# Products of a sample's eight tokens on a strip of the array, in rounds of samples

## The chip, the core and the metric

One core of a Trainium2 chip runs the whole step. The metric is device time in microseconds (us), from one launch. TensorE does the matrix products, VectorE (DVE), ScalarE (ACT) and GpSimd (POOL) the elementwise work, and SyncE (SP) issues nearly all DMAs.

## The reference

A decoder of two layers takes 272 prompt tokens (16 learned ones and 256) and 8 samples of 8 tokens. Layer 0 mixes tokens with a matrix memory of 4 heads, layer 1 with causal pooling; a gated MLP follows each. The part that matters here, for one head and one sample with its old state C (256 x 512), n and m:

```python
num = w_inter[..., None] * jnp.einsum('bhtk,bhkv->bhtv', q, C) + jnp.einsum('bhts,bhsv->bhtv', s, v)
...
h = num / jnp.maximum(jnp.abs(den), jnp.exp(-m_t))[..., None]
...
wk = w_k[..., None] * k
C_new = decay_prev[..., None, None] * C + jnp.einsum('bhsk,bhsv->bhkv', wk, v)
```

Each of the 8 samples has 4 such states of 512 KB. All are read, used by the sample's 8 tokens, updated and written back, in fp32.

## The kernel before

All 336 tokens stand in three blocks of 128, 128 and 80. The last block holds 16 prompt tokens and then the 64 of the samples, 8 rows each: sample b has rows 16 + 8b to 23 + 8b. Every engine runs its own written-out program, with semaphores between them. For each of the 4 heads (the function `head` of each engine): the projections q, k, v and the output gate (gemms of weight chunks, which ScalarE and VectorE split into a high and a low fp32r part), the prompt's scores and numerators, then the samples, then the prompt's state, the transposes of h, and the output projection, whose chunks run in four gemms. Two MLPs with the pooling layer between them follow.

The samples' part of a head, which the change rewrites, is a loop over b on TensorE (L556 to L575):

- two fp32 products (L559) of the 80 rows' queries with the two halves of C, from buffer `Cr[b % 4]`. `qm` holds zeros in the rows of other samples, so all 80 rows are computed and added to one numerator bank, `num2`, in which the prompt's part for these rows already stands (L552 to L554).
- two times three fp32r products (L572 to L574) of the sample's weighted keys `wkb` with the values. Rows of other samples are zero in `wkb`, so all 80 rows are contracted. Keys and values are in high and low parts: ScalarE makes `vh` (L841) and `wkbh` (L846), VectorE `vl` (L1137), GpSimd `wkb` (L1405) and `wkbl` (L1407). The products go to two of four banks `SB`.

VectorE then does `Cr = Cr * decay + bank` for both halves (`new_states`, L1157) and raises `c_updated`. SP (L336 to L341) waits for it, stores the buffer (L338) and, one sample later, loads the state of sample b + 4 into a buffer whose store has landed (`c_load`, L317). States 0 to 3 are loaded earlier, between weight chunks. After the last numerators (`num_ready`) ScalarE sums squares (L857), VectorE scales h (L1169), and TensorE goes on with the prompt's state (L583).

A `pe.matmul` of fp32 operands shows as two weight loads and two MATMUL records in the trace, one of fp32r as one of each. The array's strips that a product uses follow from its operands' partitions and sizes: up to 32 rows or columns give a strip of 32 at their place, more than 64 the full array.

Of the kernel before, what the change touches and what calls it, by code (L numbers as in the profile page):

```python
# [16 lines left out]
F32 = mybir.dt.float32  # L17
F32R = mybir.dt.float32r
ALU = mybir.AluOpType
# [44 lines left out]
E_FFN1 = E_POOL + 16  # L64
E_END = E_FFN1 + N_PASS * E_PASS + E_TAIL

G0 = [0, META - 2]
# [31 lines left out]
def program(nc, I, O):  # L99
    with ExitStack() as ctx:  # L100
# [50 lines left out]
        def view(at, n, parts=P):  # L151
# [18 lines left out]
        wkp = view(9280, 3 * DK).rearrange("p (s n) -> p s n", n=DK)  # L170
        wkb = view(10048, 2 * DK).rearrange("p (s n) -> p s n", n=DK)
# [3 lines left out]
        (vh, wkbh), (vl, wkbl) = (  # L175
            (a[:, 0:2].rearrange("p f t -> p (f t)")[:, 0:DV],
             a[:, 2:4].rearrange("p f t -> p (f t)")[:, 0:2 * DK].rearrange("p (s n) -> p s n", n=DK)) for a in (hh, hl))
        hf = view(0, 4 * T).rearrange("p (f t) -> p f t", t=T)
# [57 lines left out]
        c_landed = [sem(f"c_landed{s}") for s in range(4)]  # L236
        c_stored = [sem(f"c_stored{s}") for s in range(4)]
        wkp_ready, wkb_ready = sem("wkp_ready"), sem("wkb_ready")
        vh_ready, vl_ready, wkbh_ready, wkbl_ready = sem("vh_ready"), sem("vl_ready"), sem("wkbh_ready"), sem("wkbl_ready")
        e_zero, cnew_ready, c_updated = sem("e_zero"), sem("cnew_ready"), sem("c_updated")  # L240
# [27 lines left out]
        def _(sp):  # L268
# [42 lines left out]

            def c_load(h, b):
                if not (isinstance(h, int) and h == 0 and b < 4):

                    sp.wait_ge(c_stored[b % 4], 32 * h + 16 * (b // 4))
                src = I["state_mlstm_C"][0, b].rearrange("h (k p) v -> p (h k) v", p=P)
                sp.dma_start(Cr[:, b % 4], src[:, bass.ds(2 * h, 2), :]).then_inc(c_landed[b % 4], 16)  # L317

            def head(h, c):
                for k in range(KT // 2):  # L320
                    chunk(c, k, [(lambda r, j=j: r[:, :, j * DK:(j + 1) * DK],
                                  w_in[:, 2 * k:2 * k + 2, bass.ds(j * QK_W + h * DK, DK)]) for j in range(2)])
                for blk in range(2):
                    if blk == 1:
                        if isinstance(h, int) and h == 0:
                            sp.wait_ge(gcol_mm, 1)
                        for b in range(4):
                            c_load(h, b)
                    for k in range(KT // 2):
# [6 lines left out]
                for b in range(NB):  # L336
                    sp.wait_ge(c_updated, NB * h + b + 1)
                    sp.dma_start(dst[b].rearrange("h (k p) v -> p (h k) v", p=P)[:, bass.ds(2 * h, 2), :],  # L338
                                 Cr[:, b % 4]).then_inc(c_stored[b % 4], 16)
                    if 1 <= b <= 4:  # L340
                        c_load(h, b - 1 + 4)  # L341

# [70 lines left out]
        def _(pe):  # L413
# [72 lines left out]
            def head(h, c, e):  # L486
# [66 lines left out]
                pe.matmul(num2, PS1[:, P:T - P], vtok[:, 1, :], start=False, stop=False)  # L553
                pe.matmul(num2, PS2[0:TL, :], vtok[0:TL, 2, :], start=False, stop=False)  # L554

                for b in range(NB):  # L556
                    pe.wait_ge(c_landed[b % 4], 32 * h + 16 * (b // 4 + 1))
                    for k in range(2):
                        m_ = pe.matmul(num2, qm[:, k, b * TL:(b + 1) * TL], Cr[:, b % 4, k, :], start=False,  # L559
                                       stop=(b == NB - 1 and k == 1))  # L560
                    if b == NB - 1:
                        m_.then_inc(num_ready, 1)
                    if b == 0:
                        pe.wait_ge(vl_ready, h + 1)
                    pe.wait_ge(wkbl_ready, NB * h + b + 1)
                    if b < 2:
                        pe.wait_ge(evac, e + 12)
                    else:
                        pe.wait_ge(c_updated, NB * h + b - 1)
                    for k in range(2):  # L570
                        new, ks = SB[2 * (b % 2) + k][:, :], slice(k * P, (k + 1) * P)
                        pe.matmul(new, wkbh[0:TL, b % 2, ks], vh[0:TL, :], start=True, stop=False)  # L572
                        pe.matmul(new, wkbh[0:TL, b % 2, ks], vl[0:TL, :], start=False, stop=False)
                        m_ = pe.matmul(new, wkbl[0:TL, b % 2, ks], vh[0:TL, :], start=False, stop=True)  # L574
                    m_.then_inc(cnew_ready, 1)  # L575

# [11 lines left out]

                pe.wait_ge(c_updated, NB * h + NB)
                pe.wait_ge(hn_ready, 3 * h + 3)  # L590
# [159 lines left out]
        def _(act):  # L750
# [64 lines left out]
            def head(h, c, e):  # L815
# [21 lines left out]
                m_.then_inc(vtok_a, 1)  # L837
                his(c, 22, 23)
                act.wait_ge(vtok_a, h + 1)
                act.wait_ge(vtok_v, h + 1)  # L840
                nc.scalar.activation(vh[0:TL, :], vtok[0:TL, 2, :], ACT.Copy).then_inc(vh_ready, 1)  # L841

                def keys_high(b0, b1):
                    for b in range(b0, b1):
                        act.wait_ge(wkb_ready, NB * h + b + 1)
                        nc.scalar.activation(wkbh[0:TL, b % 2], wkb[0:TL, b % 2], ACT.Copy).then_inc(wkbh_ready, 1)  # L846

                keys_high(0, 2)
                his(c, 23, 28)
                act.wait_ge(evac, e + 12)  # L850
                nc.scalar.activation(o, o, ACT.Sigmoid).then_inc(sig_done, 1)
                sqrt_table()
                for s, (t0, n) in enumerate(TOK):
                    if s == 2:
                        keys_high(2, NB)
                    act.wait_ge(num_ready, 3 * h + s + 1)
# [152 lines left out]
        def _(dve):  # L1009
# [69 lines left out]
            def head(h, c, e):  # L1079
# [54 lines left out]
                m_.then_inc(vtok_v, 1)  # L1134
                los(c, 22, 24)
                dve.wait_ge(vh_ready, h + 1)
                V.tensor_tensor(vl[0:TL, :], vtok[0:TL, 2, :], vh[0:TL, :].bitcast(F32), ALU.subtract).then_inc(vl_ready, 1)  # L1137
                los(c, 24, 27)
                dve.wait_ge(chunk_used, c + 24)
# [12 lines left out]

                def new_states(b0, b1):
                    for b in range(b0, b1):
                        dve.wait_ge(cnew_ready, NB * h + b + 1)
                        for k in range(2):
                            m_ = V.scalar_tensor_tensor(Cr[:, b % 4, k], Cr[:, b % 4, k], WI[:, NS * b + NS - 1:NS * b + NS],  # L1157
                                                        SB[2 * (b % 2) + k][:, :], ALU.mult, ALU.add)
                        m_.then_inc(c_updated, 1)

                new_states(0, NB - 1)

# [5 lines left out]
                for s, (t0, n) in enumerate(TOK):  # L1168
                    V.tensor_scalar(hn[0:n, s], SA[s][0:n, :], stat[0:n, 7, s:s + 1], None, ALU.mult).then_inc(hn_ready, 1)  # L1169
                new_states(NB - 1, NB)  # L1170
                dve.wait_ge(ht_ready, h + 1)
# [175 lines left out]
        def _(pool):  # L1347
# [49 lines left out]
            def head(h):  # L1397
                first = isinstance(h, int)
                pool.wait_ge(pm_ready, h + 1)
                pool.wait_ge(ktok_ready, h + 1)  # L1400
                for b in range(NB):
                    if not (first and b < 2):
                        wait_apart(pool, pool_passed, cnew_ready, NB * h + b - 1)
                    col = X2 + META + NS * b + NS - 1
                    G.tensor_scalar(wkb[0:TL, b % 2], ktok[0:TL, 2], X[0:TL, col:col + 1], None, ALU.mult).then_inc(wkb_ready, 1)  # L1405
                    wait_apart(pool, pool_passed, wkbh_ready, NB * h + b + 1)
                    G.tensor_tensor(wkbl[0:TL, b % 2], wkb[0:TL, b % 2], wkbh[0:TL, b % 2].bitcast(F32),  # L1407
                                    ALU.subtract).then_inc(wkbl_ready, 1)
                    if b == 1:
                        G.tensor_scalar(wkp[:, 0], ktok[:, 0], X[:, X1 - 1:X1], None, ALU.mult)  # L1410
                        G.tensor_scalar(wkp[:, 1], ktok[:, 1], X[:, X2 - 1:X2], None, ALU.mult)
                        G.tensor_scalar(wkp[0:TL, 2], ktok[0:TL, 2], X[0:TL, X2 + META - 1:X2 + META], None,
                                        ALU.mult).then_inc(wkp_ready, 1)

# [83 lines left out]
```

## Time and profile before

| | |
|---|---|
| time, median of 3 runs (range) | 2729.91 us (2729.54 to 2730.79) |
| span of the profiled execution, first to last instruction | 2730.8 us |
| busy: PE / PEld / DVE / ACT / POOL | 2631.1 / 2523.8 / 1405.0 / 1004.8 / 222.7 us |
| mean granted TensorE clock | 0.985 |
| the four samples' parts, L559 to L574, about | 148 to 175, 315 to 341, 483 to 508, 649 to 675 us |

The page gives no time of the profiled execution beyond its span, which lies in the range of the runs. The matmul records overlap, since each ends after its successor has begun: what one costs is read from the distance between starts. Samples take some 105 us of the span in all.

### The profile page before, as it was taken

Reading aid. Unit: us, or ns where it says so; the run is one execution under the profiler, and the core shown is the slowest. Engines: PE = TensorE matmul, PEld = TensorE weight load, DVE = VectorE, ACT = ScalarE, POOL = GpSimd, SP = SyncE. Lnnn points to the kernel's source line nnn. Section 1 sums busy time; section 2 is a strip of 40 time slices with the busy share of each in tenths; the row PEclk is TensorE's granted clock in tenths of the full one; section 3 lists DMA queues with packets and bytes.
Section 4 is the critical chain, followed back from the end, with each engine's and each line's share of the span. In section 5 each row is a group of like instructions: output and inputs, shape, how many; then the busy total and the mean of one; then the engine's idle time right before and its main releaser. Section 6 shows DMA issues by size and latency. Waiting matters only on the chain. (4 is left out here: it accounts for less than half of the span.)

```text
span 2730.8 us, 44822 instructions
## 1 busy us (share of the span) xinstructions
PE 2631.1 (96%) x16761; PEld 2523.8 (92%) x16761; DVE 1405.0 (51%) x2094; ACT 1004.8 (37%) x1345; POOL 222.7 (8%) x306
## 2 busy tenths in 40 slices
PE   7999999999999999999999997599999999999998
PEld 5969789797999999999999997599999999999997
DVE  5444444444754454454445446965455454554545
ACT  4323333233443332333333336244343342333435
POOL 1110201102200000000000003610000000000002
PEclk9999999999999999999999998799999999999999
DMA  4545445454344444444444434144444444444443
GB/s 137 163 153 164 164 124 166 156 163 162 125 143 149 144 140 141 140 140 133 151 144 133 147 128 134 48 142 149 153 144 151 149 147 149 146 149 148 141 141 108
DMA packets 224748, 389.77 MB, mean 143 GB/s; under 512 B 25829, under 2 KB 53045, under 8 KB 223965
## 3 DMA queue, kind: packets, MB, share of 16 engines
q1 hardware_dynamic: 222511, 382.93, 44.0%
q10 hardware_dynamic: 2045, 4.00, 0.4%
q8 instruction: 155, 2.54, 0.4%
q14 instruction: 37, 0.30, 0.0%
HBM read 363.40 MB, written 23.43 MB: 142 GB/s over the span
## 5 line engine op out<-in xcount | busy, mean ns | idle before, releaser
L1019 DVE TENSOR_TENSOR w_lo<-w_raw,w_hi 128x1024 fp32r<-128x1024 f32 x664 | 815.9, 1235 | 1043.8 <-ACT w_hi L759 1041.5
L759 ACT ACTIVATE w_hi<-w_raw 128x1024 fp32r<-128x1024 f32 x664 | 699.0, 1058 | 1364.6 <-PE bank L419 1328.8
L417 PE MATMUL bank<-xh,w_hi 128*128 128x336 f32 (+2 forms) x3584 | 1135.6, 317 | 49.6 <-issue 23.2
L418 PE MATMUL bank<-xl,w_hi 128*128 128x336 f32 (+2 forms) x3584 | 1129.7, 315 | 0.0
L419 PE MATMUL bank<-xh,w_lo 128*128 128x336 f32 (+2 forms) x3584 | 1127.4, 315 | 0.0
L417 PEld LDWEIGHTS bank<-xh,w_hi 128*128 128x128 f32 x3584 | 676.7, 189 | 58.5 <-issue 44.9
L419 PEld LDWEIGHTS bank<-xh,w_lo 128*128 128x128 f32 x3584 | 678.5, 189 | 0.0
L418 PEld LDWEIGHTS bank<-xl,w_hi 128*128 128x128 f32 x3584 | 677.7, 189 | 0.3
L417 PE MATMUL bank<-hh,w_hi 128*128 128x336 f32 (+1 forms) x1632 | 511.7, 314 | 4.5 <-issue 4.5
L419 PE MATMUL bank<-hh,w_lo 128*128 128x336 f32 (+1 forms) x1632 | 511.4, 313 | 0.0
L418 PE MATMUL bank<-hl,w_hi 128*128 128x336 f32 (+1 forms) x1632 | 511.3, 313 | 0.0
L417 PEld LDWEIGHTS bank<-hh,w_hi 128*128 128x128 f32 x1632 | 306.9, 188 | 5.0 <-issue 5.0
L419 PEld LDWEIGHTS bank<-hh,w_lo 128*128 128x128 f32 x1632 | 307.8, 189 | 0.0
L418 PEld LDWEIGHTS bank<-hl,w_hi 128*128 128x128 f32 x1632 | 307.4, 188 | 0.0
L1429 POOL COPY area<-area 128x18 f32<-128x18 f32 x86 | 35.4, 412 | 1760.9 <-DVE area L1215 1760.9
L1038 DVE TENSOR_TENSOR x<-bank,x 128x336 f32<-128x336 f32 (+1 forms) x256 | 110.2, 492 | 68.2 <-PE bank L419 68.2
L1157 DVE SCALAR_TENSOR_TENSOR area<-area,bank 128x512 f32<-128x512 f32 x64 | 44.9, 743 | 68.6 <-PE bank L574 68.6
L1390 POOL TENSOR_TENSOR acc<-acc,area 128x336 f32<-128x336 f32 x60 | 63.1, 1051 | 25.1 <-ACT area L778 17.5
L559 PE MATMUL bank<-area 128*80 128x512 f32 x128 | 60.8, 597 | 3.1 <-DMA area<-in_state_mlstm_C 3.1
L1405 POOL TENSOR_SCALAR area<-area 80x256 f32<-80x256 f32 x32 | 29.5, 923 | 419.9 <-ACT area L829 322.5
L922 ACT ACTIVATE area<-area 128x352 f32<-128x352 f32 (+1 forms) x86 | 42.4, 493 | 57.8 <-DVE area L1223 57.8
L928 ACT ACTIVATE hh<-area 128x336 fp32r<-128x336 f32 (+1 forms) x86 | 36.5, 479 | 67.1 <-DVE area L1236 67.1
(247 smaller groups left out, 1257.4 us busy)
## 6 DMA issues: line engine op xcount, KB each, us to landing
w_raw<-in_w_up SPq DMA_DIRECT2D x640, 256.0 KB, 2.8
w_raw<-in_w_down SPq DMA_DIRECT2D x336, 256.0 KB, 3.4
w_raw<-in_w_mlstm_in SPq DMA_DIRECT2D x192, 256.0 KB, 3.1
area<-in_state_mlstm_C SPq DMA_DIRECT2D x32, 512.0 KB, 5.3
w_raw<-in_w_mlstm_out SPq DMA_DIRECT2D x64, 256.0 KB, 3.0
out_C_sample<-area SPq DMA_DIRECT2D x32, 512.0 KB, 3.0
w_raw<-in_w_up SPq DMA_DIRECT2D x64, 192.0 KB, 2.5
w_raw<-in_w_pool SPq DMA_DIRECT2D x16, 256.0 KB, 3.1
```

The lines of the kernel that those rows point to most:

```text
L417: pe.matmul(out, wh, xhk, start=first, stop=False)
L418: pe.matmul(out, wh, xlk, start=False, stop=False)
L419: return pe.matmul(out, wl, xhk, start=False, stop=last)
L559: m_ = pe.matmul(num2, qm[:, k, b * TL:(b + 1) * TL], Cr[:, b % 4, k, :], start=False, stop=(b == NB - 1 and k == 1))
L759: nc.scalar.activation(w_hi[:, s], w_raw[:, s], ACT.Copy).then_inc(hi_done, 1)
L922: nc.scalar.activation(Tt[:, t, a0:GW - 2], Tt[:, t, a0:GW - 2], ACT.Silu).then_inc(silu_ready, 1)
L928: nc.scalar.activation(hh[:, 4 * q + t, a0:], fh[:, t, a0:], ACT.Copy).then_inc(hh_ready, 1)
L1019: V.tensor_tensor(w_lo[:, s], w_raw[:, s], w_hi[:, s].bitcast(F32), ALU.subtract).then_inc(lo_done, 1)
L1038: V.tensor_tensor(x[:, 4 * n + t, c0:], banks[t][:, c0:T], x[:, 4 * n + t, c0:], ALU.add).then_inc(evac, 1)
L1157: m_ = V.scalar_tensor_tensor(Cr[:, b % 4, k], Cr[:, b % 4, k], WI[:, NS * b + NS - 1:NS * b + NS], SB[2 * (b % 2) + k][:, :], ALU.mult, A ...
L1390: m_ = G.tensor_tensor(acc[:, :], acc[:, :], sqf[:, kt % 4], ALU.add)
L1429: m_ = G.tensor_copy(last[:, q, t].rearrange("p (b s) -> p b s", s=2), E[:, t, NP - NS:].rearrange("p (b s) -> p b s", s=NS + 2)[:, :, NS:])
```

## The change

The 8 samples are put into an order, `ORDER`, and four rounds of places p in it: three places, three, one, one. Samples of one round have their 8 rows in different strips of 32 rows of the last block (rows 0 to 31, 32 to 63, 64 to 79). A numerator product now has only the strip's rows as output (128 array rows x 32 columns), a state product contracts only the strip's rows (32 array rows x 128 columns), with whole fp32 keys and values: the parts `vh`, `vl`, `wkbh`, `wkbl` go. The keys are weighted for four classes of samples rather than for each sample. In each round the numerators of all its samples are issued first, half 0 of each and then half 1, and then the state products in the same order, one bank of `SB` each, four in rotation. The prompt's part of these rows, the product with `PS2`, moves behind the last round's numerators. VectorE's updates follow the order of the products, one half of a state each. SP stores a state when its second half is updated and then loads as before, place p + 4 one place later.

```diff
+ROUNDS = ((0, 1, 2), (3, 4, 5), (6,), (7,))
+ORDER = (0, 2, 6, 1, 3, 7, 4, 5)
+CLASS = (0, 1, 0, 1, 2, 3, 0, 1)
+ITEMS = [(p, k) for r in ROUNDS for k in range(2) for p in r]
+NI = len(ITEMS)
...
+        wkb = (view(10048, 2 * DK).rearrange("p (s n) -> p s n", n=DK), view(576, 2 * DK).rearrange("p (s n) -> p s n", n=DK))
+        wsum = view(1088, 2)
...
+        def strip(b):
+
+            r0 = (META + NS * b) // 32 * 32
+            return slice(r0, min(r0 + 32, TL))
...
+                src = I["state_mlstm_C"][0, ORDER[p]].rearrange("h (k p) v -> p (h k) v", p=P)
+                sp.dma_start(Cr[:, p % 4], src[:, bass.ds(2 * h, 2), :]).then_inc(c_landed[p % 4], 16)
...
+                for p in range(NB):
+                    sp.wait_ge(c_updated, NI * h + (ITEMS.index((p, 1)) + 1))
+                    sp.dma_start(dst[ORDER[p]].rearrange("h (k p) v -> p (h k) v", p=P)[:, bass.ds(2 * h, 2), :],
+                                 Cr[:, p % 4]).then_inc(c_stored[p % 4], 16)
+                    if 1 <= p <= 4:
+                        c_load(h, p - 1 + 4)
...
-                pe.matmul(num2, PS2[0:TL, :], vtok[0:TL, 2, :], start=False, stop=False)
...
+                i = 0
+                for rnd in ROUNDS:
+                    for p in rnd:
+                        pe.wait_ge(c_landed[p % 4], 32 * h + 16 * (p // 4 + 1))
                     for k in range(2):
+                        for p in rnd:
+                            b = ORDER[p]
+                            own = strip(b)
+                            m_ = pe.matmul(SA[2][own, :], qm[:, k, b * TL + own.start:b * TL + own.stop], Cr[:, p % 4, k, :],
+                                           start=False, stop=False, skip_group_check=True)
+                    if rnd == ROUNDS[-1]:
+                        pe.matmul(num2, PS2[0:TL, :], vtok[0:TL, 2, :], start=False, stop=True).then_inc(num_ready, 1)
+                    if rnd == ROUNDS[0]:
+                        pe.wait_ge(wkb_ready, h + 1)
                         pe.wait_ge(evac, e + 12)
...
                     for k in range(2):
+                        for p in rnd:
+                            b = ORDER[p]
+                            own = strip(b)
+                            if i >= 4:
+                                pe.wait_ge(c_updated, NI * h + (i - 3))
+                            pe.matmul(SB[i % 4][:, :], wkb[CLASS[b] // 2][own, CLASS[b] % 2, k * P:(k + 1) * P],
+                                      vtok[own, 2, :], start=True, stop=True).then_inc(cnew_ready, 1)
+                            i += 1
...
-                pe.wait_ge(c_updated, NB * h + NB)
+                pe.wait_ge(c_updated, NI * h + NI)
...
-                        nc.scalar.activation(wkbh[0:TL, b % 2], wkb[0:TL, b % 2], ACT.Copy).then_inc(wkbh_ready, 1)
...
+                def new_states(i0, i1):
+                    for i in range(i0, i1):
+                        p, k = ITEMS[i]
+                        b = ORDER[p]
+                        dve.wait_ge(cnew_ready, NI * h + (i + 1))
+                        V.scalar_tensor_tensor(Cr[:, p % 4, k], Cr[:, p % 4, k], WI[:, NS * b + NS - 1:NS * b + NS],
+                                               SB[i % 4][:, :], ALU.mult, ALU.add).then_inc(c_updated, 1)
+
+                new_states(0, NI - 2)
...
+                pool.wait_ge(qm_ready, h + 1)
+                ends = X[0:TL, X2 + META + NS - 1:XW:NS]
+                G.tensor_tensor(wsum[0:TL, :], ends[:, 0:2], ends[:, 2:4], ALU.add).then_inc(wsum_done, 1)
+                wait_apart(pool, pool_passed, wsum_done, 2 * h + 1)
+                G.tensor_tensor(wsum[0:TL, :], wsum[0:TL, :], ends[:, 6:8], ALU.add).then_inc(wsum_done, 1)
+                wait_apart(pool, pool_passed, wsum_done, 2 * h + 2)
+                for n, col in enumerate((wsum[0:TL, 0:1], wsum[0:TL, 1:2], ends[:, 4:5], ends[:, 5:6])):
+                    m_ = G.tensor_scalar(wkb[n // 2][0:TL, n % 2], ktok[0:TL, 2], col, None, ALU.mult)
+                m_.then_inc(wkb_ready, 1)
```

## Rows read from the trace of the kernel before

**Rows 1.** The page: the engines' busy time, and the granted clock in 40 slices.

```profile
PE 2631.1 (96%) x16761; PEld 2523.8 (92%) x16761; DVE 1405.0 (51%) x2094; ACT 1004.8 (37%) x1345; POOL 222.7 (8%) x306
...
PEclk9999999999999999999999998799999999999999
```

**Rows 2.** Groups on PE: busy us, mean ns of one, idle before, what ended it.

```profile
L559 PE MATMUL bank<-area 128*80 128x512 f32 x128 | 60.8, 597 | 3.1 <-DMA area<-in_state_mlstm_C 3.1
```

**Rows 3.** Timeline of PE, last head: start, duration, and idle time before in brackets.

```profile
648.00 1.02 PE L554 MATMUL bank<-area 80*80 80x512 f32 x2
648.86 1.88 PE L559 MATMUL bank<-area 128*80 128x512 f32 x4
...
651.97 1.88 PE L559 MATMUL bank<-area 128*80 128x512 f32 x4
...
671.88 1.92 PE L559 MATMUL bank<-area 128*80 128x512 f32 x4
...
676.36 2.84 PE L583 MATMUL bank<-area 128*128 128x512 f32 x6 [1.16 <-DVE area L1169]
```

**Rows 4.** Timeline of DVE, third head.

```profile
486.15 1.41 DVE L1157 SCALAR_TENSOR_TENSOR area<-area,bank 128x512 f32<-128x512 f32 x2 [5.82 <-PE bank L574]
```

**Rows 5.** Timeline of SP's DMA queue, third head.

```profile
487.58 3.51 SPq L338 DMA_DIRECT2D out_C_sample<-area  x2
491.28 0.40 SPq L317 DMA_DIRECT2D area<-in_state_mlstm_C  x1
...
494.37 0.40 SPq L317 DMA_DIRECT2D area<-in_state_mlstm_C  x1
```

**Rows 6.** DMA issues, 650 to 676 us: count, KB, median us to landing.

```profile
out_C_sample<-area SPq DMA_DIRECT2D x7, 512.0 KB, 3.1
area<-in_state_mlstm_C SPq DMA_DIRECT2D x4, 512.0 KB, 4.7
```

**Rows 7.** All issues of line L317, the loads of states.

```profile
DMA to landing us min/median/max: 3.9/5.3/9.3
```

**Rows 8.** All issues of line L338, the stores of states.

```profile
DMA to landing us min/median/max: 2.7/3.0/4.4
```

**Rows 9.** Groups on POOL, ACT and DVE that make the keys' and values' parts.

```profile
L1405 POOL TENSOR_SCALAR area<-area 80x256 f32<-80x256 f32 x32 | 29.5, 923 | 419.9 <-ACT area L829 322.5 <-PE bank L574 97.4
L1407 POOL TENSOR_TENSOR hl<-area,hh 80x256 fp32r<-80x256 f32 x32 | 23.6, 737 | 158.9 <-ACT hh L846 158.9
...
L846 ACT ACTIVATE hh<-area 80x256 fp32r<-80x256 f32 x32 | 13.3, 415 | 82.3 <-POOL area L1405 82.3
...
L1137 DVE TENSOR_TENSOR hl<-area,hh 80x512 fp32r<-80x512 f32 x4 | 2.7, 676 | 0.0
```

**Rows 10.** Timeline of PE at the history transposes of an MLP (16 rows).

```profile
789.12 0.32 PE L419 MATMUL bank<-xh,w_lo 128*128 128x336 f32 x1
789.37 0.42 PE L627 MATMUL bank<-ident,area 16*128 16x16 f32 x4
```

**Rows 11.** Timeline of PE in the second MLP's first pass.

```profile
1741.00 0.62 PE L417 MATMUL bank<-xh,w_hi 128*128 128x336 f32 x1 [8.54 <-issue]
1741.41 0.48 PE L418 MATMUL bank<-xl,w_hi 128*128 128x336 f32 x1
1741.69 0.48 PE L419 MATMUL bank<-xh,w_lo 128*128 128x336 f32 x1
...
1747.01 0.32 PE L417 MATMUL bank<-xh,w_hi 128*128 128x336 f32 x1
1747.16 0.31 PE L418 MATMUL bank<-xl,w_hi 128*128 128x336 f32 x1
```

**Rows 12.** Timeline of PE some 30 us later.

```profile
1773.15 0.39 PE L417 MATMUL bank<-xh,w_hi 128*128 128x322 f32 x1 [2.31 <-issue]
...
1774.49 0.47 PE L419 MATMUL bank<-xh,w_lo 128*128 128x322 f32 x1
...
1777.71 0.32 PE L419 MATMUL bank<-xh,w_lo 128*128 128x322 f32 x1
```

More of the change, by code:

```diff
@@ L170, in program @@
         wkp = view(9280, 3 * DK).rearrange("p (s n) -> p s n", n=DK)
-        wkb = view(10048, 2 * DK).rearrange("p (s n) -> p s n", n=DK)
+        wkb = (view(10048, 2 * DK).rearrange("p (s n) -> p s n", n=DK), view(576, 2 * DK).rearrange("p (s n) -> p s n", n=DK))
+        wsum = view(1088, 2)
         Cst = view(10560, 2 * DV).rearrange("p (k n) -> p k n", n=DV)
         Cr = view(11584, 4 * 2 * DV).rearrange("p (s k n) -> p s k n", s=4, k=2)
-        (vh, wkbh), (vl, wkbl) = (
-            (a[:, 0:2].rearrange("p f t -> p (f t)")[:, 0:DV],
-             a[:, 2:4].rearrange("p f t -> p (f t)")[:, 0:2 * DK].rearrange("p (s n) -> p s n", n=DK)) for a in (hh, hl))
+        def strip(b):
+            r0 = (META + NS * b) // 32 * 32
+            return slice(r0, min(r0 + 32, TL))
         hf = view(0, 4 * T).rearrange("p (f t) -> p f t", t=T)
@@ L237, in program @@
         c_stored = [sem(f"c_stored{s}") for s in range(4)]
+        wsum_done = sem("wsum_done")
         wkp_ready, wkb_ready = sem("wkp_ready"), sem("wkb_ready")
-        vh_ready, vl_ready, wkbh_ready, wkbl_ready = sem("vh_ready"), sem("vl_ready"), sem("wkbh_ready"), sem("wkbl_ready")
         e_zero, cnew_ready, c_updated = sem("e_zero"), sem("cnew_ready"), sem("c_updated")
@@ L310, in _, with c_load @@
                          I["state_mlstm_m"].rearrange("a b h -> a (b h)").to_broadcast([P, NB * H])).then_inc(in_gate, 16)
[L312 to L317, printed above, removed]
+            def c_load(h, p):
+                if not (isinstance(h, int) and h == 0 and p < 4):
+                    sp.wait_ge(c_stored[p % 4], 32 * h + 16 * (p // 4))
+                src = I["state_mlstm_C"][0, ORDER[p]].rearrange("h (k p) v -> p (h k) v", p=P)
+                sp.dma_start(Cr[:, p % 4], src[:, bass.ds(2 * h, 2), :]).then_inc(c_landed[p % 4], 16)
             def head(h, c):
@@ L335, in head @@
                 dst = O["C_sample"][0]
[L336 to L341, printed above, removed]
+                for p in range(NB):
[4 more added lines that the diff above has]
+                        c_load(h, p - 1 + 4)
             def ffn(i, c, j, nq, nt):
@@ L553, in head @@
                 pe.matmul(num2, PS1[:, P:T - P], vtok[:, 1, :], start=False, stop=False)
-                pe.matmul(num2, PS2[0:TL, :], vtok[0:TL, 2, :], start=False, stop=False)
-                for b in range(NB):
-                    pe.wait_ge(c_landed[b % 4], 32 * h + 16 * (b // 4 + 1))
+                i = 0
+                for rnd in ROUNDS:
+                    for p in rnd:
+                        pe.wait_ge(c_landed[p % 4], 32 * h + 16 * (p // 4 + 1))
                     for k in range(2):
[L559 to L566, printed above, removed]
+                        for p in rnd:
[7 more added lines that the diff above has]
+                        pe.wait_ge(wkb_ready, h + 1)
@@ L567, in head @@
                         pe.wait_ge(evac, e + 12)
-                    else:
-                        pe.wait_ge(c_updated, NB * h + b - 1)
                     for k in range(2):
[L571 to L574, printed above, removed]
@@ L575, in head @@
-                    m_.then_inc(cnew_ready, 1)
+                        for p in rnd:
[6 more added lines that the diff above has]
+                            i += 1
@@ L837, in head @@
                 m_.then_inc(vtok_a, 1)
[L838 to L845, printed above, removed]
-                        nc.scalar.activation(wkbh[0:TL, b % 2], wkb[0:TL, b % 2], ACT.Copy).then_inc(wkbh_ready, 1)
-                keys_high(0, 2)
-                his(c, 23, 28)
+                his(c, 22, 28)
                 act.wait_ge(evac, e + 12)
@@ L853, in head @@
                 for s, (t0, n) in enumerate(TOK):
-                    if s == 2:
-                        keys_high(2, NB)
                     act.wait_ge(num_ready, 3 * h + s + 1)
@@ L1134, in head @@
                 m_.then_inc(vtok_v, 1)
[L1135 to L1138, printed above, removed]
+                los(c, 22, 27)
                 dve.wait_ge(chunk_used, c + 24)
@@ L1151, in head @@
                 step(V.tensor_tensor(stat[:, 1], stat[:, 2], stat[:, 2], ALU.mult))
[L1153 to L1161, printed above, removed]
+                def new_states(i0, i1):
[6 more added lines that the diff above has]
+                new_states(0, NI - 2)
                 dve.wait_ge(ss_done, 3 * h + 3)
@@ L1169, in head @@
                     V.tensor_scalar(hn[0:n, s], SA[s][0:n, :], stat[0:n, 7, s:s + 1], None, ALU.mult).then_inc(hn_ready, 1)
-                new_states(NB - 1, NB)
+                new_states(NI - 2, NI)
                 dve.wait_ge(ht_ready, h + 1)
@@ L1400, in head @@
                 pool.wait_ge(ktok_ready, h + 1)
[L1401 to L1413, printed above, removed]
+                pool.wait_ge(qm_ready, h + 1)
[7 more added lines that the diff above has]
+                m_.then_inc(wkb_ready, 1)
+                G.tensor_scalar(wkp[:, 0], ktok[:, 0], X[:, X1 - 1:X1], None, ALU.mult)
+                G.tensor_scalar(wkp[:, 1], ktok[:, 1], X[:, X2 - 1:X2], None, ALU.mult)
+                G.tensor_scalar(wkp[0:TL, 2], ktok[0:TL, 2], X[0:TL, X2 + META - 1:X2 + META], None,
+                                ALU.mult).then_inc(wkp_ready, 1)
             head(0)
```

## The prediction

> **What bounds the kernel now.** The page first: TensorE is busy 96% of the span, VectorE half of it, and the granted clock stands at full speed in nearly every slice, those of the four heads among them [rows 1]. So a microsecond that TensorE loses or saves in the samples' part of a head is one of the time, and that part runs four times. The groups on TensorE next: the numerator products L559 stand idle only 3.1 us in the whole run for a state that has not landed [rows 2]. Then the timeline of one such part. An fp32 product of 512 columns is two records whose starts are 0.43 us apart, 0.86 us in all (L554 at 648.00, L559 at 648.86); I call one record a pass. The next sample's numerators begin 3.11 us after the first's, four passes (1.72) and six fp32r records of 0.23 each. The last numerators begin at 671.88 and are through at 673.6 [rows 3]. From L554, which the change moves to the end, to the last numerators is 648.00 to 673.6, **25.6 us**: this is what the new rounds are measured against. What follows (squares, scaling, L583 after 1.16 us idle) hangs on the last numerators in both kernels, and the last state products lie inside it.
>
> Under this runs a second chain, through the four buffers of states: product, VectorE's update (1.41 us for two halves, 0.70 for one, begun some 0.2 us after the last pass's 0.43 us) [rows 4], store, landing of the store, load, landing of the load. A store is issued as its update ends (487.56 and 487.58) [rows 4, 5]. The load of sample 4 follows the second store, at 491.28, and the later loads follow their stores by 0.6 us [rows 5]. A store lands in 3.1 us and a load in 4.7 in the last head [rows 6], over the run 3.9 to 9.3 for loads and 2.7 to 4.4 for stores [rows 7, 8]. One sample's turn of this chain is about 0.6 + 1.4 + 3.7 + 4.7 = 10.4 us after its products end, against three other samples' 9.3 us on TensorE. It is hidden, and only just: that is where the 3.1 us come from.
>
> **The change part by part.** Removed beside the path: ScalarE's 32 `wkbh` of 0.42 us, VectorE's four `vl` of 0.68, GpSimd's 32 `wkbl` of 0.74 and 28 of 32 `wkb` [rows 9]; I count nothing for them, for the 3.11 us from sample to sample are full of TensorE's own products [rows 3]. GpSimd's four new key products a head are 4 x 0.92 = 3.7 us, begun where the old first one was, a whole gemm ahead of their use (the old ones waited 322 us in all for keys [rows 9]); without that cover they would cost 3.7 us a head. The sums of weights beside them are products of two columns, under that.
>
> On TensorE: numerators were 32 passes a head and stay 32. State products were 48 records of 0.23, 11.1 us, and become 32 passes, 13.8 us. So on the full array's terms the change adds 2.7 us a head. What can be saved is overlap of samples on different strips. The trace has no two products on different strips, so I bound it: nothing (a round of three takes 12 passes for its numerators, 5.2 us) to complete (4 passes, 1.7 us). Between: the two passes of one product use the same strip and follow each other, and products are issued in order, so a product's first pass can lie only beside the last pass of the one before; six products then take 7 passes, **3.0 us**. I take that, since the records of the trace start in program order, two by two. Rounds of one sample have nothing to overlap, 1.7 us for either kind. A change of strip costs some time: before the transposes of 16 rows the start is 0.25 us after the gemm's last instead of 0.155, 0.1 more [rows 10]. I take 0.2 us each way between kinds, eight times a head.
>
> By the Trainium skill (TensorE: Matmul & The Clock Gate, Part 3) three column strips ran 2.38 times as fast as one after another, matmuls starting and ending in strict order; 5.2 us would be 2.2, within the bounds above. The skill's TensorEngine Tiling (Array Packing), Key Properties, says that a change of tiling mode drains the engine; rows 10 agree, with 0.1 us.
>
> On TensorE alone a head's rounds would be 6.4 + 6.4 + 3.8 + 2.8 (of the last its numerators, the moved product of 0.86 and a switch) = 19.4 us against 25.6. But the other chain has changed more. Round 2 needs places 3, 4 and 5 at once, so TensorE stands until the load of place 5 has landed; that load follows the landing of place 1's store and the store of place 2, and these need the second halves of round 1, items 4 to 6 of its six. Round 3 waits for the load of place 6, which SP issues behind the store of place 3, so after round 2's fourth update. The lookahead of three samples is gone twice a head. The clock of a head, from its first numerators:
>
> Round 1: numerators to 3.0, state products from 3.2, the first ready for VectorE at 4.3; four updates back to back end at 7.1, the fifth at 7.8, the sixth at 8.5. Stores of places 0 and 1 at 7.1 and 7.8. Store 0 lands at 10.2 and frees load 4; behind it store 2 at 10.6, store 1 has landed, load 5 at 11.2, landed at **15.9**. TensorE was through at 6.6: it stands 9.3 us.
>
> Round 2: after such a stop TensorE is slow. After 8.54 us idle the gemm's records start 0.28 us apart, from 1741.4 to 1747.0, then 0.15 [rows 11]: the two levels, 1.2 and 2.4 GHz, and 6 us at the lower. So the numerators take 6.0 instead of 3.0, to 21.9; state products from 22.1; the first update begins at 23.2 and the fourth ends at 26.0. Store 3, then load 6 at 26.5, landed at **31.2**. Load 7 follows at 29.2 when store 3 has landed, and lands at 33.9. TensorE was through at 25.5: 5.7 us idle.
>
> Round 3: idle 2.3 us is enough for a slow patch (0.47 instead of 0.32 us a record 1.3 us later, until 1777.7) [rows 12], so I count this round slow as well: 3.4 + 0.2 + 3.4, to 38.2. Round 4 at full clock: 0.2 + 1.7 + 0.2 + 0.9, last numerators at **41.2**.
>
> So 41.2 - 25.6 = 15.6 us a head, four times 62. On the span of 2730.8 that is 2793; the median of the runs lies 0.9 lower: **2792**.
>
> **The rivals.** The ends of the overlap first. Complete overlap: place 5 lands at 14.6, the rounds end at 38.5, 12.9 a head, 2782. For it speaks the strips' independence, against it the two passes on one strip. No overlap: place 5 lands at 18.4, round 2's numerators take 8.2, round 3 starts at 36.4 after so short a stop that I count it at full clock, the rounds end at 43.1, 17.5 a head, 2800. In neither does overlap decide: the reloads do.
>
> The clock holds: with the stops as above but no slow patches, 3.0 and 3.4 go, 9.2 a head, **2767** (with complete overlap too, 6.7 a head, 2757). Against it are rows 11 and 12. Or the clock stays low through round 4 and into the prompt's state, the transposes and the first output gemm: 2.6 and some 5 us more a head, 2822.
>
> Faster: the reloads stay hidden. TensorE alone takes 19.4 us, 6.2 under the old 25.6, or 25 us less in all, 2705. It decides if the two stops, here 9.3 and 5.7 us, sum to less than 6.2 with no slow patch. For that, stores and loads together would have to be 9 us quicker over the two turns of a head; with the shortest of the run (2.7 and 3.9) [rows 7, 8] they are 2 to 3 us quicker. No product overlaps and the change does nothing but add its 2.7 us a head and no wait: 2741, excluded by the same rows.
>
> **How the numbers follow.** Chances: the sum as written 0.40, no overlap with reload stops 0.18, complete overlap 0.14, the clock holds 0.12, the clock stays low 0.08, reloads hidden 0.04, a small net of either sign 0.04. The forecast is the first's. The range goes from the clock that holds with complete overlap, 2757, to the clock that stays low, 2822. Runs agree to 1.3 us in 2730, so 0.2% is about what can be told from no change. Slower 0.93, the same 0.03, faster 0.04.
>
> **What would show it.** Right: in each head two stops of TensorE before L559's successors, of about 9 and 6 us, released by the loads of states, records 0.86 us apart after the first, and updates in VectorE in blocks of six, six, two and two. The last numerators 41 us after the first. Starts of neighbouring products on different strips 0.86 us apart (no overlap), 0.43 with two records abreast, or nearly together. Wrong: stops under 3 us together, which would mean that stores and loads were much quicker with TensorE and VectorE out of their way, or records that keep 0.43 us after a stop.

## The result and the profile after

The changed kernel takes 2795.4 us (median of 4 runs, 2787.5 to 2803.0) against 2730.1 for the kernel before on the same chip: ratio 1.024, 95% interval 1.022 to 1.025. It is slower by 65 us; 2792 was forecast. The span of its profiled execution is 2793.7 us, 62.9 more than before. The page, its lines for TensorE:

```profile
PE 2635.2 (94%) x16697; PEld 2497.1 (89%) x16697; DVE 1400.0 (50%) x2090; ACT 989.7 (35%) x1309; POOL 183.0 (7%) x266
...
PEclk9979989899899999999999999789999999999999
```

TensorE is busy 94% instead of 96% of a longer span, and the clock row has dips below 9 in the four heads, where [rows 1] has none at that place. The waits of TensorE give the first half of the reason:

```profile
PE bank L571 <- DMA area<-in_state_mlstm_C: 64.0, 8, 10.6
```

The numerators (L571, before L559) stand 64.0 us for states that have not landed, in eight stops, two a head, the longest of 10.6; before it was 3.1 in all [rows 2]. The timeline of TensorE in the third head shows both stops and the rounds around them:

```profile
517.30 1.91 PE L571 MATMUL bank<-area 128*32 128x512 f32 x12
519.14 3.74 PE L584 MATMUL bank<-area 32*128 32x512 f32 x12
533.21 3.63 PE L571 MATMUL bank<-area 128*32 128x512 f32 x12 [10.32 <-DMA area<-in_state_mlstm_C]
536.76 4.04 PE L584 MATMUL bank<-area 32*128 32x512 f32 x12
546.65 3.62 PE L571 MATMUL bank<-area 128*32 128x512 f32 x4 [5.84 <-DMA area<-in_state_mlstm_C]
550.20 2.39 PE L584 MATMUL bank<-area 32*128 32x512 f32 x4
552.52 1.90 PE L571 MATMUL bank<-area 128*32 128x512 f32 x4
554.35 1.09 PE L574 MATMUL bank<-area 80*80 80x512 f32 x2
555.37 1.98 PE L584 MATMUL bank<-area 32*128 32x512 f32 x4
557.99 4.47 PE L594 MATMUL bank<-area 128*128 128x512 f32 x6 [0.65 <-DVE area L1164]
```

Read the starts. Round 1's twelve numerator records take 1.84 us to the next kind (517.30 to 519.14): four passes of 0.43 us and 0.1 for the change of strip, so three samples run abreast. Round 2's twelve take 3.55 us (533.21 to 536.76), 0.85 a pass, half speed; round 3's four take as long (546.65 to 550.20); round 4's four are back at 1.83. The last numerators, with the moved product, are through at 555.4, 38.1 us after the first. Then the prompt's state (L594, before L583) is slow again: six records in 4.47 us, where [rows 3] has 2.84.

In the first head round 4 is slow too (the same columns):

```profile
147.50 1.91 PE L571 MATMUL bank<-area 128*32 128x512 f32 x12
...
184.75 3.62 PE L571 MATMUL bank<-area 128*32 128x512 f32 x4
188.31 1.53 PE L574 MATMUL bank<-area 80*80 80x512 f32 x2
189.77 1.98 PE L584 MATMUL bank<-area 32*128 32x512 f32 x4
```

The four heads end their last numerators 42.3, 42.5, 38.1 and 37.8 us after the first ones. The granted clock by stretches of the third head (columns: busy time of each engine, then the clock, DMA share and GB/s) says that the slow records are the clock's: means of 0.71, 0.63 and 0.74, mixed from its two levels of 0.5 (1.2 GHz) and 1 (2.4 GHz):

```profile
517.00:533.00 16.00, 5.89 (x25) 1.64 (x24) 4.04 (x6) 1.20 (x4) 0.00 (x0) 0.71 0.53 178
533.00:546.00 13.00, 7.60 (x24) 2.11 (x24) 4.04 (x6) 0.00 (x0) 0.00 (x0) 0.63 0.30 90
546.00:562.00 16.00, 14.70 (x24) 4.47 (x25) 5.37 (x10) 0.98 (x3) 0.00 (x0) 0.74 0.36 137
```

SP's DMA queue in the same head, the chain under the stops:

```profile
523.05 1.06 SPq L347 DMA_DIRECT2D out_C_sample<-area  x2
526.16 0.40 SPq L326 DMA_DIRECT2D area<-in_state_mlstm_C  x1
526.74 0.37 SPq L347 DMA_DIRECT2D out_C_sample<-area  x1
527.40 0.40 SPq L326 DMA_DIRECT2D area<-in_state_mlstm_C  x1
540.98 0.37 SPq L347 DMA_DIRECT2D out_C_sample<-area  x1
541.54 0.40 SPq L326 DMA_DIRECT2D area<-in_state_mlstm_C  x1
```

Load 5 is issued at 527.40 and round 2 begins at 533.21, 5.8 us later; load 6 at 541.54, and round 3 begins 5.1 us later. Before, SP issued a load as soon after a store (0.6 us), but three samples of work lay between the load and its use [rows 5].

### The profile page after: what moved, and what is told of

It is laid out like the page before. It is cut to its first block and busy times, and to the rows that moved or that the text cites. A ratio compares the mean times of both kernels' runs of the same rounds, so it can differ in the third digit from the quotient of the medians.

```text
span 2793.7 us, 44530 instructions
## 1 busy us (share of the span) xinstructions
PE 2635.2 (94%) x16697; PEld 2497.1 (89%) x16697; DVE 1400.0 (50%) x2090; ACT 989.7 (35%) x1309; POOL 183.0 (7%) x266
## 5 line engine op out<-in xcount | busy, mean ns | idle before, releaser
L571 PE MATMUL bank<-area 128*32 128x512 f32 (+1 forms) x128 | 47.7, 856 | 64.0 <-DMA area<-in_state_mlstm_C 64.0
L571 PEld LDWEIGHTS bank<-area 128*32 128x32 f32 (+1 forms) x128 | 8.0, 131 | 96.0 <-issue 69.4
L855 ACT ACTIVATE area<-bank 128x512 f32<-128x512 f32 (+1 forms) x12 | 7.1, 589 | 157.5 <-PE bank L574 157.2
```

What stands on the lines that cost most here:

```text
L571: m_ = pe.matmul(SA[2][own, :], qm[:, k, b * TL + own.start:b * TL + own.stop], Cr[:, p % 4, k, :], start=False, stop=False, skip_group_ch ...
L855: nc.scalar.activation(junk[0:n], SA[s][0:n, :], ACT.Square, accum_out=stat[0:n, 3, s:s + 1]).then_inc(ss_done, 1)
```

## The experiments

Each row is one kernel and its ratio to the kernel before on the same chip. The theory behind the forecast: the rounds wait for reloads, and the stops cost their length and a spell at the low clock. Its rivals: the work on strips itself is what costs, or the low clock alone.

| run | us, median | ratio to before (95% interval) |
|---|---|---|
| singles | 2746.7 | 1.007 (1.0053 to 1.0086) |
| full_array | 2809.1 | 1.030 (1.0282 to 1.0316) |
| warm | 2775.8 | 1.018 (1.0165 to 1.0199) |
| load6_early | 2782.4 | 1.020 (1.018 to 1.0214) |
| pairs | 2783.1 | 1.020 (1.018 to 1.0211) |
| six_buffers | 2726.4 | 0.999 (0.9978 to 0.9999) |
| six_full_array | 2734.4 | 1.002 (1.0007 to 1.0026) |
| warm_strip | 2822.6 | 1.034 (1.0312 to 1.0373) |
| late_full | 2780.0 | 1.018 (1.0167 to 1.0196) |
| six_late_full | 2713.5 | 0.995 (0.9934 to 0.996) |
| six_kept | 2710.0 | 0.994 (0.9928 to 0.9959) |
| six_kept_late | 2717.7 | 0.996 (0.9946 to 0.9974) |

The kernel before took 2728.3 to 2730.1 us on the chips of these runs and of the result, so a difference between two rows carries some 2 us beside the scatter of the runs.

**singles: strips without rounds.**

```diff
-ROUNDS = ((0, 1, 2), (3, 4, 5), (6,), (7,))
+ROUNDS = tuple((p,) for p in range(8))
```

> Strips and all else as in the changed kernel, but eight rounds of one sample. If the reloads behind rounds of three are what costs (theory), each sample again has three others between its update and its successor's use: a sample takes 1.83 + 0.1 + 1.72 + 0.1 = 3.75 us on TensorE, the last numerators come at 7 x 3.75 + 1.83 + 0.1 + 0.86 = 29 us against 25.6 before, so some +14 us, 2744, no stop over 1 us and no slow patch. If the strips themselves cost (rival: switches, fp32 on a strip), the time stays above 2775.

Measured: 2746.7, as expected. A sample's step is 3.74 us where before it was 3.11 [rows 3], no numerators wait for a state, and the last ones end at 29.0 us in every head. So the new products with nothing abreast cost 18 us of the 65, and going over to rounds the other 47. The 18 are not all the strips': by the prediction's count, which no run separates, the whole fp32 keys and values are 2.7 us a head of them. The clock stays at its upper level over the samples (third head; columns as above):

```profile
490.00:520.00 30.00, 30.00 (x66) 7.91 (x65) 10.46 (x14) 1.76 (x6) 0.00 (x0) 1.00 0.58 202
```

**full_array: rounds without strips.** All 80 rows are contracted, as before; state products then sum the samples of a class, which is not what the reference computes.

```diff
-m_ = pe.matmul(SA[2][own, :], qm[:, k, b * TL + own.start:b * TL + own.stop], Cr[:, p % 4, k, :],
+m_ = pe.matmul(num2, qm[:, k, b * TL:(b + 1) * TL], Cr[:, p % 4, k, :],
...
-pe.matmul(SB[i % 4][:, :], wkb[CLASS[b] // 2][own, CLASS[b] % 2, k * P:(k + 1) * P], vtok[own, 2, :], start=True, stop=True)
+pe.matmul(SB[i % 4][:, :], wkb[CLASS[b] // 2][0:TL, CLASS[b] % 2, k * P:(k + 1) * P], vtok[0:TL, 2, :], start=True, stop=True)
```

> Rounds and waits as in the changed kernel, but every product on the full 80 rows as before, so no two lie side by side; the state products then sum the samples of a class, and the new states are not the reference's. Theory (reloads): both stops stay (8 us and 4 to 6 us), the rounds get longer by the lost overlap, about 2800 to 2815. Rival (strips cost): near 2741, the price of the fp32 state products alone.

Measured: 2809.1. The strips with their overlap save some 15 us net in the changed kernel; the loss is there without them, and larger. TensorE in the third head:

```profile
519.87 5.31 PE L571 MATMUL bank<-area 128*80 128x512 f32 x12
525.02 5.31 PE L584 MATMUL bank<-area 80*128 80x512 f32 x12
539.49 8.13 PE L571 MATMUL bank<-area 128*80 128x512 f32 x12 [9.15 <-DMA area<-in_state_mlstm_C]
547.46 5.31 PE L584 MATMUL bank<-area 80*128 80x512 f32 x12
```

The stop is here as well and the low clock after it (8.0 us for what took 5.15), but it is over within round 2. Round 3 is slow behind the second stop too; round 4 and the prompt's state are at full speed in all heads.

**warm: the stops filled.** Products of constants that nobody reads, about as long as each stop.

```diff
+                    if rnd in ROUNDS[1:3]:
+                        pe.wait_ge(den_read, h + 1)
+                        for _ in range(11 if rnd == ROUNDS[1] else 6):
+                            pe.matmul(SA[3][:, 0:XW], ident[:, :], mask[:, :], start=True, stop=True)
```

> The changed kernel with products of constants into an idle bank in the two stops, 11 and 6 of 0.83 us, that nobody reads. If the slow clock after the stops is a part of the loss: rounds 2 to 4 at full clock, last numerators at about 34 us instead of 38 to 42, the prompt's state 1.7 us quicker, some 31 us less in all, 2764. If the stops alone cost: 2795 as before, or more if the fillers overrun the stop. If the strips cost: 2795.

Measured: 2775.8, some 18 to 20 us less than the changed kernel. Rounds 2 to 4 run at 0.43 us a pass but for a few records, and the last numerators end at 33.5 to 34.7 us, as expected: the low clock costs these 18 to 20 us, net of the fillers. The time is 12 us above the expectation. Of these 3.4 are the prompt's state of heads 3 and 4, which is still slow (7.7 us to its last record instead of 6.0); the rest was not traced.

**load6_early: one reload taken out of the queue's order.**

```diff
-                    if 1 <= p <= 4:
-                        c_load(h, p - 1 + 4)
+                    for late in ((), (4,), (5, 6), (), (7,), (), (), ())[p]:
+                        c_load(h, late)
```

> The changed kernel, but SP issues the load of place 6 right behind that of place 5 instead of behind the store of place 3, so it no longer needs round 2's updates. Theory (reloads): the second stop of 5.8 us goes, a smaller one appears before round 4 (load 7 still waits for store 3), 2 to 6 us a head less, 2770 to 2787. Rival (strips or clock alone): 2795.

Measured: 2782.4. Round 3 begins at 23 to 25 us with no stop, and round 4 waits instead, for load 7, until 31 to 32 us. Of the second stop's 5.8 us some 3 come back.

**pairs: rounds of two.**

```diff
-ROUNDS = ((0, 1, 2), (3, 4, 5), (6,), (7,))
-ORDER = (0, 2, 6, 1, 3, 7, 4, 5)
+ROUNDS = ((0, 1), (2, 3), (4, 5), (6, 7))
+ORDER = (0, 2, 6, 3, 1, 4, 7, 5)
```

> The changed kernel with four rounds of two samples on different strips: the four buffers now hold two rounds, so while one is reloaded another is in the products. Theory (reloads): rounds 1 and 2 run without a stop, places 4 and 5 land at about 14.5 us of the head where TensorE is through at 7, one stop of some 7 us with a slow patch after it, last numerators at 24 to 26 us as in the kernel before (25.6): 2733, 2724 to 2742. If overlap on strips were what pays whatever the reloads do: 2700.

Measured: 2783.1, a clear miss. The expectation went wrong over the order on SP's queue. Third head, TensorE:

```profile
519.86 3.62 PE L571 MATMUL bank<-area 128*32 128x512 f32 x8 [8.00 <-DMA area<-in_state_mlstm_C]
523.41 3.78 PE L584 MATMUL bank<-area 32*128 32x512 f32 x8
533.47 3.63 PE L571 MATMUL bank<-area 128*16 128x512 f32 x8 [6.27 <-DMA area<-in_state_mlstm_C]
```

Its SP queue, behind round 3:

```profile
528.01 0.37 SPq L347 DMA_DIRECT2D out_C_sample<-area  x1
528.57 0.40 SPq L326 DMA_DIRECT2D area<-in_state_mlstm_C  x1
```

The last load stands on SP behind the store of place 4 (528.01), and so behind round 3's updates; round 4, which needs it, stops 6.3 us. Both late rounds run at half speed. A round of two stops as often as one of three.

**six_buffers: the stops all but taken away.** Two more buffers for states: the prompt's state area, and an area of queries and keys that is free by then. Places 0 to 5 are loaded ahead, and only places 6 and 7 wait for a store. The last class of keys is made after round 2 for lack of room.

```diff
+NR = 6
...
+        SLOT = [Cr[:, s] for s in range(4)] + [Cst, view(0, 2 * DV).rearrange("p (k n) -> p k n", n=DV)]
...
-                    if 1 <= p <= 4:
-                        c_load(h, p - 1 + 4)
+                    if 1 <= p <= NB - NR:
+                        c_load(h, p - 1 + NR)
```

> The changed rounds with six buffers of states: the fifth is the prompt state's staging area, the sixth a part of the memory of the queries and keys, both idle then; states 0 to 5 are loaded ahead, places 6 and 7 behind the stores of places 0 and 1. One class of keys is weighted later for want of room. Theory (reloads): rounds 1 and 2 follow each other, load 6 lands at 13.5 and load 7 at 15.7 us of the head, last numerators at 20 us against 25.6 before: 2710 (2700 to 2720), faster than both kernels. If the rounds have another price (strips, clock, VectorE's updates): above 2730.

**six_full_array: the same on all 80 rows** (state products again sum the samples of a class; the edit is that of full_array).

> Six buffers and the same rounds, but every product on the full 80 rows, so none lie side by side; the state products sum the samples of a class, and the new states are not the reference's. With the reloads hidden the difference to six buffers on strips is what overlap is worth: last numerators at about 27 us, 2735. If overlap is worth nothing: the same as with six buffers on strips.

Measured: 2726.4 and 2734.4, the second as expected. With six buffers on strips, waits for states fall from 64.0 to 6.6 us and 69 us of time go: the stops, and what hung on them, were more than the whole loss. But 2710 had been expected with strips, so overlap is worth 8 us here where 25 were forecast, and in the third head of six_buffers, which stops only 2.0 us, one sees why:

```profile
488.16 1.91 PE L585 MATMUL bank<-area 128*32 128x512 f32 x12
490.00 3.74 PE L600 MATMUL bank<-area 32*128 32x512 f32 x12
495.77 3.17 PE L585 MATMUL bank<-area 128*32 128x512 f32 x4 [2.03 <-DMA area<-in_state_mlstm_C]
...
506.63 4.45 PE L610 MATMUL bank<-area 128*128 128x512 f32 x6 [0.65 <-DVE area L1179]
```

Round 3 and the prompt's state run slow. In the fourth head round 2 is slow too, 2.81 us for its numerators, and nothing stopped ahead of it. six_full_array has no stop at all, is never slow in its heads and ends its last numerators at 26.6 us in all four. Its third head, rounds 1 and half of 2 (columns as above):

```profile
483.00:499.00 16.00, 16.00 (x39) 6.22 (x38) 4.48 (x6) 0.98 (x4) 0.00 (x0) 1.00 0.33 109
```

Is it the stop of 2.0 us, or the strips?

**warm_strip: the fillers of warm on one strip of 32 rows.**

```diff
-pe.matmul(SA[3][:, 0:XW], ident[:, :], mask[:, :], start=True, stop=True)
+pe.matmul(SA[3][:, 0:XW], ident[0:32, :], mask[0:32, :], start=True, stop=True)
```

> The products of constants that fill the two stops (11 before round 2, 6 before round 3 in each head, read by nobody) are moved to one strip of 32 rows; number and size of the records stay. Theory that the clock goes by whether TensorE is busy: as with the full-array products, rounds 2 to 4 at 0.43 us a record, last numerators at 33.5 to 34.7 us, about 2776. Rival, that records on strips of 32 do not hold the clock: rounds 2 and 3 at 0.85 us a record as in the changed kernel, last numerators at 38 to 43 us, 2785 to 2800; the fillers themselves then turn slow as well.

Measured: 2822.6, some 46 us over warm, and past the rival's range. Windows of the third head (columns as above):

```profile
529.00:536.00 7.00, 7.00 (x31) 2.36 (x30) 3.40 (x6) 1.49 (x6) 0.00 (x0) 1.00 0.12 44
536.00:550.00 14.00, 14.00 (x18) 5.34 (x17) 0.64 (x1) 0.00 (x0) 0.00 (x0) 0.50 0.56 187
```

TensorE is busy 14.00 of 14.00 us there, and the clock stands at 0.50. The median of a filler record is 1.03 us against 0.58 in warm; the fillers turn slow and overrun the stops that they fill. So the clock stood at its lower level while the profile shows TensorE busy throughout. In warm, the same number of records on the full array saw it come back (third head; TensorE's busy time, clock, DMA share, GB/s):

```profile
503.00:514.00 11.00, 11.00 (x23) 0.84 0.67 238
```

Its fillers follow round 1 with no stop, and the clock is low at first, 0.62 in the mean from 503 to 507 us, then 0.97 from 507 to 514 and 1.00 after that. There too it had fallen behind a round on strips, and full-array records ran while it rose.

**late_full: the changed kernel with rounds 3 and 4 on all 80 rows.** The two samples' classes hold no other sample, so the computation is the same.

```diff
-                            own = strip(b)
+                            own = strip(b) if len(rnd) > 1 else slice(0, TL)
```

> The changed kernel with its four buffers, but the two rounds of one sample on the full 80 rows. Theory that records on strips let the clock fall and full rows bring it back: rounds 2 and 3 start after stops of about 10 and 5 us as before and slow, but round 4 and the prompt's state run at 0.43 us a record in all heads (in the changed kernel slow in two of four): last numerators at 37.5 to 38.5 us in every head, about 2785 to 2789. Rival, that the stops alone set the clock: round 4 and the prompt's state stay slow in some heads, last numerators at 38 to 42.5 us, 2795 as before.

Measured: 2780.0, some 14 to 15 us less than the changed kernel: last numerators at 37.0 to 38.9 us, 2.3 earlier in the mean, and 1.65 in the prompt's state, which is quick in all heads; four times that is 16. The rival is out. The total falls under the expected 2785 to 2789, which was too high for the expectation's own steps. The third head:

```profile
534.07 3.70 PE L571 MATMUL bank<-area 128*80 128x512 f32 x4 [4.91 <-DMA area<-in_state_mlstm_C]
537.57 2.89 PE L584 MATMUL bank<-area 80*128 80x512 f32 x4
540.29 1.88 PE L571 MATMUL bank<-area 128*80 128x512 f32 x4
...
545.59 2.84 PE L594 MATMUL bank<-area 128*128 128x512 f32 x6 [0.84 <-DVE area L1164]
```

Round 3 is slow after its stop as before, but round 4 and L594 are at full speed.

**six_late_full: the same edit on six buffers.**

> Six buffers, rounds of three on strips, but the two rounds of one sample on the full 80 rows (the class of keys of these two holds no other sample, so nothing else changes). If strips of 32 let the clock fall and full rows bring it back: round 3 still starts slow, since round 2 before it ran on strips, but the slow patch ends earlier than in round 4 and the prompt's state; 2715 to 2722 against 2726 with strips throughout. Rival, that strips have no part in it: no change from 2726, with the same slow patches.

**six_kept: and one full-array product of constants, 0.83 us, ahead of rounds 2 and 3.**

```diff
+                    if rnd in ROUNDS[1:3]:
+                        pe.wait_ge(den_read, h + 1)
+                        pe.matmul(SA[3][:, 0:XW], ident[:, :], mask[:, :], start=True, stop=True)
```

> As the run with six buffers and late rounds on full rows, and one full-array product of constants (0.83 us, read by nobody) ahead of rounds 2 and 3. If work on the full array holds the clock: no slow patch, last numerators at about 19.5 us, 2705 to 2712. Rival, that the clock falls by something else or that so little work does not hold it: slow patches stay, last numerators 21 to 25 us, 2717 to 2726.

**six_kept_late: two such products ahead of round 3 alone, inside its wait.**

> Six buffers, late rounds on full rows, and two full-array products of constants (1.7 us, read by nobody) ahead of round 3 alone, inside the 2.3 us in which TensorE waits for the state of place 6 anyway; none ahead of round 2. If that suffices to hold the clock: round 3 starts at 13.4 us and at 0.43 us a record, last numerators at 18.3 to 18.9 us, 2704 to 2708. Rival, that the clock has fallen before, by the two rounds on strips: fillers and round 3 slow, last numerators 19.5 to 22 us, 2711 to 2716.

Measured: 2713.5, 2710.0 and 2717.7. The first is 1.5 us under its range: round 3 is slow behind its stop in three heads and round 2 with no stop in the fourth, but round 4 and the prompt's state are quick in all. The second is in its range. Both beat the kernel before by about half a per cent and, by their intervals, cannot be told apart; so what the product of constants does is read from the trace, not from the time. In six_kept's third head round 3 and L613 (the prompt's state) are at full speed:

```profile
475.58 1.91 PE L588 MATMUL bank<-area 128*32 128x512 f32 x12
477.43 3.74 PE L603 MATMUL bank<-area 32*128 32x512 f32 x12
481.10 1.10 PE L581 MATMUL bank<-mask,ident 128*128 128x496 f32 x2
482.05 1.94 PE L588 MATMUL bank<-area 128*80 128x512 f32 x4
...
490.85 2.84 PE L613 MATMUL bank<-area 128*128 128x512 f32 x6 [0.84 <-DVE area L1182]
```

Its last numerators end at 19.1 to 20.6 us, 6 under the kernel before in the mean; in one head a spell of half speed stayed. six_kept_late misses the range of its theory and lies 1.7 us over its rival's, and it tells most. Its third head:

```profile
472.04 3.74 PE L604 MATMUL bank<-area 32*128 32x512 f32 x12
475.71 3.54 PE L589 MATMUL bank<-area 128*32 128x512 f32 x12
479.18 3.91 PE L604 MATMUL bank<-area 32*128 32x512 f32 x12
483.03 3.43 PE L582 MATMUL bank<-mask,ident 128*128 128x496 f32 x4
486.29 1.88 PE L589 MATMUL bank<-area 128*80 128x512 f32 x4
```

No row in it shows an idle time, yet round 2 falls to half speed (475.71) and the four full-array records, meant to hold the clock, run at half speed themselves (3.26 us to the next start instead of 1.7). Behind them round 3 is at 0.43 us a record. The fourth head shows the same; in the first two, round 2 keeps its speed and the full-array records behind it are slow (3.42 and 3.23 us). So the rival's reason holds: the rounds on strips had already lost the clock. It was back while full-array records ran, too late to be free.

## Why the prediction was right, step by step

**The stops** were the mechanism, shown by six_buffers (without them 69 us go) and by singles (no rounds, no stops, a loss of 18 us instead of 65). There are two a head, of 10.3 and 5.8 us in the third, where 9.3 and 5.7 were forecast, released by loads 5 and 6.

**Start of round 2**, forecast at 15.9: 533.21 - 517.30 = 15.9. The exactness is luck. The overlap was complete, four passes for twelve records, not seven; so the stores of places 0 and 1 were issued at 5.8 us instead of 7.1 and load 5 at 10.1 instead of 11.2. The load, taken at 4.7 us from the last head [rows 6], took 5.8 from its issue to round 2's start; the median over the run is 5.7. The median of [rows 7], 5.3, would have been the better choice: two loads and three stores now go out within 4.8 us.

**The overlap** was therefore the mis-sized term. That a product's two passes follow each other in one strip did not keep the others from running beside both. The rival "complete overlap" had this right and still gave too low a time, 2782, for it kept the load's 4.7 us and the short low clock. By the Trainium skill (TensorE: Matmul & The Clock Gate, Part 3) three column strips gain 2.38; here 12 x 0.43 = 5.15 us became 1.84, 2.8 times, and the measurement decides.

**Round 2 slow, load 6, round 3 slow** came as forecast, with other sizes. Round 2's numerators took 3.55 us (forecast 6.0, for seven passes at half speed); the fourth update was out at 23.7 us (26.0), round 3 began at 29.4 (31.2) and took 5.9 (7.0) in this head, 7.25 in the first.

**Round 4 at full clock, the end of the head as before**: this step failed in part. Round 4 was slow in two heads, and the prompt's state in all four, six records in some 4.5 us for 2.84, 1.65 us a head. The rival "the clock stays low" had this, with more of it than came. The prediction put the low clock down to the stops alone; the runs show that rounds on strips lose it too.

**The sum.** The last numerators came at 40.2 us in the mean of the heads, forecast 41.2; before it was 26.2, 26.0, 24.6 and 25.6, mean 25.6 as forecast. That is 14.6 us, and 1.65 in the tail: 16.2 against 15.6, four times 64.9, of which the span shows 62.9; the 2.0 between them were not traced. Better overlap was paid back by longer loads and a longer low clock, and so a sum with three wrong terms came within 4 us: that is luck.

**The parts costed at nothing**, the removed copies and GpSimd's new keys, show no wait on TensorE. A switch from numerators to state products cost 0.1 us, half of what was taken; the way back cost the 0.2 that was taken (1.83 and 1.91 us in singles, for four passes of 0.43).

**Faster, if the reloads were hidden**, forecast as 19.4 us of TensorE's own work a head and 2705: six_kept reaches 19.1 to 20.6 us and 2710. The rival's price came true, in part by luck: a round of three takes 5.5 us where 6.4 were summed, and two products of constants put about 2 us back. Its condition takes two more buffers and something against the low clock.

## What to carry to other kernels

Work that is put abreast needs its operands abreast: a round of three takes three buffers at once, and with four the lookahead that hid nearly every reload is gone, so count buffers and follow the store and load queue to the next round before counting the overlap. What TensorE saves on strips is worth little if its clock falls on them; look at the distance of records after each such stretch, and put work on the full array where nothing is gained by a strip (late_full: 14 to 15 us for two rounds of one sample a head). A forecast that comes out to 0.1% can still have several terms wrong, so check it term by term.

## What the runs showed of the hardware

Two things had not been forecast. fp32 products on three column strips run fully abreast, though each is two records: 1.84 us for twelve. And the granted clock falls to 1.2 GHz in stretches on strips of 32 without a stop, in some heads: it is at 0.50 with TensorE busy 14.00 of 14.00 us in warm_strip, it falls in round 2 of two heads of six_kept_late, and never in the heads of six_full_array, whose rounds have the same order on all 80 rows. In the changed kernel's fourth head, too, TensorE stops at 704.35, and the clock is 0.50 over the whole of 704.70 to 714.50; over full_array's stop of 9.15 us, from 530.3 to 539.4, it is 0.75 in the mean. The Trainium skill (TensorE: Matmul & The Clock Gate, Part 1) puts the fall down to an idle TensorE; the traces agree for the stops ([rows 11], and full_array's round 2) and differ here. Strips alone are not the whole of it: singles runs on them one sample at a time for 29 us a head at 1.00, and only the prompt's state behind is slow in two of four heads. What sets singles apart from a round of three or from fillers on a row strip was not tried, and why the clock falls on strips stays open.
